# Three of four block pairs of a decoder layer's three projections by Strassen's scheme, and the queries' norm moved into the softmax scale

**Profiler page.** How to read it: one execution, slowest core, us unless ns; L and a number is a source line. 1 busy time by engine, 2 the same in 40 slices (tenths; PEclk the granted TensorE clock), 3 DMA queues, 4 the chain that set the end, 5 groups by cost and what they waited for, 6 DMA issues and landing times. The chain is left out here.

```text
span 1297.2 us, 18692 instructions
## 1 busy us (share of the span) xinstructions
PE 1254.9 (97%) x7252; PEld 778.2 (60%) x7252; DVE 628.3 (48%) x1076; ACT 405.1 (31%) x987; POOL 374.1 (29%) x427
## 2 busy tenths in 40 slices
PE   6999999999999999999999998999999999999995
PEld 5788888888888888874455454333333433333332
DVE  4224898989889898751122216422211222221225
ACT  4023636455563636431101124111111111111113
POOL 3256746647574844301100001700000000000011
PEclk9999999999999999999999998999999999999998
DMA  7794212212321213523253525699999999999996
GB/s 220 246 335 114 82 34 82 66 50 65 82 66 50 73 43 82 147 80 120 66 212 120 202 98 195 262 403 426 426 425 425 427 427 424 425 426 426 426 423 259
DMA packets 130858, 290.64 MB, mean 224 GB/s; under 512 B 6420, under 2 KB 109049, under 8 KB 112733
## 3 DMA queue, kind: packets, MB, share of 16 engines
q1 hardware_dynamic: 125168, 277.89, 56.6%
q0 software_dynamic: 3552, 8.20, 1.6%
q10 hardware_dynamic: 2061, 3.50, 0.8%
HBM read 269.32 MB, written 24.12 MB: 226 GB/s over the span
## 5 line engine op out<-in xcount | busy, mean ns | idle before, releaser
L2087 DVE TENSOR_SCALAR ee<-ee 128x256 f32<-128x256 f32 x32 | 10.1, 316 | 333.0 <-ACT ee L1974 333.0
L2066 POOL DMA_INDIRECT expert_out<-yy,row_at x30 | 29.5, 982 | 390.1 <-ACT yy L1960 385.5
L714 PE MATMUL bank<-h_sums,ring 128*128 128x256 f32 x384 | 92.2, 383 | 0.0
L714 PEld LDWEIGHTS bank<-h_sums,ring 128*128 128x128 f32 x384 | 71.8, 190 | 10.0
L1765 PE MATMUL bank<-x_rows,select 128*64 128x512 bf16 x416 | 62.8, 382 | 0.0
L714 PE MATMUL bank<-h_sums,weights_0hi 128*128 128x256 f32 x256 | 60.5, 379 | 0.0
L714 PE MATMUL bank<-h_mix,weights_0lo 128*128 128x256 f32 x256 | 58.7, 382 | 1.4 <-PEq L179 1.4
L724 PE MATMUL bank<-weights_0lo,h_mix 128*128 128x128 f32 x512 | 59.2, 276 | 0.0
L1361 PE MATMUL bank<-weights_2down,ring 128*128 128x512 f32 x128 | 57.1, 597 | 1.7 <-DVE weights_2down L1563 1.7
L1361 PE MATMUL bank<-x_rows,ring 128*128 128x512 f32 x128 | 55.2, 593 | 3.1 <-PEq L472 3.1
L724 PEld LDWEIGHTS bank<-weights_0lo,h_mix 128*128 128x128 f32 x512 | 57.9, 192 | 0.3
(11 more groups left out here) (385 smaller groups left out, 2647.0 us busy)
## 6 DMA issues: line engine op xcount, KB each, us to landing
weights_0lo<-in_w_gate_up SPq DMA_DIRECT2D x11, 2048.0 KB, 17.4
weights_0hi<-in_w_gate_up SPq DMA_DIRECT2D x11, 2048.0 KB, 21.8
weights_0down<-in_w_down SPq DMA_DIRECT2D x11, 2048.0 KB, 21.5
weights_1down<-in_w_down SPq DMA_DIRECT2D x11, 2048.0 KB, 22.6
weights_1lo<-in_w_gate_up SPq DMA_DIRECT2D x11, 2048.0 KB, 18.2
weights_1hi<-in_w_gate_up SPq DMA_DIRECT2D x11, 2048.0 KB, 22.6
weights_2lo<-in_w_gate_up SPq DMA_DIRECT2D x10, 2048.0 KB, 17.8
ring<-in_w_gate_up SPq DMA_DIRECT2D x10, 2048.0 KB, 22.2
```

The costliest lines, as they stand in the source:

```text
L714: mm = pe.matmul(bank[:, 0:HALF_T], w[:, k], h[:, k], start=(fresh and k == 0), stop=(k == HALF_K - 1), skip_group_check=True)
L2066: pool.indirect_dma_start(out=half_rows, out_offset=bass.IndirectOffsetOnAxis(ap=row_at[:, e:e + 1], axis=0), in_=yy[e % 2][:], in_offset= ...
L2087: st.link(dve.tensor_scalar(ee[q][:], ee[q][:], BIG, 1.0, ALU.min, ALU.add))
```

**Old kernel.**

| | before |
|---|---|
| time, median of 3 runs | 1300.7 us (1300.2 to 1300.74) |
| the profiled execution's own time | 1298.96 us |
| its span in the profile | 1297.2 us |
| TensorE busy | 1254.9 us (97% of the span) |
| VectorE, ScalarE, GpSimd busy | 628.3, 405.1, 374.1 us |
| mean granted clock of TensorE | 0.995 |
| landing of one block of 512 KB into the ring (`w_out`, `w_cq`, `w_co`) | 5.6, 3.6, 3.7 us (medians) |

**Task.**

```python
x = x + mix @ w_out                                   # 512x1024 @ 1024x1024
h = rms_norm(x, cross_norm)                           # x * rsqrt(mean(x^2) + eps) * gain
q = (h @ w_q).reshape(B, S, 4, 256)                   # 512x1024 @ 1024x1024
s = einsum('bqhd,bmhd->bhqm', q, k) * 256 ** -0.5     # k, v: from the normed memory
o = einsum('bhqm,bmhd->bqhd', softmax(s), v)
x = x + o.reshape(B, S, 1024) @ w_o                   # 512x1024 @ 1024x1024
x = x + hierarchical_moe(rms_norm(x, ffn_norm))       # 32 SwiGLU experts, top 2 of one group of 8
return rms_norm(x, final_norm)
```

**Change tried.** Blocks 0 and 1 of each projection stay as they were. The other six form three pairs. A pair's product (256 output features, 1024 input features, 512 tokens) is split in two along each of the three and computed from seven products of 128x512 weights on 256 tokens, instead of eight, by Strassen's scheme in Winograd's form. Four sums of weight quarters per pair are made by GpSimd in place and in a spare buffer, four sums of token quarters per projection by VectorE. VectorE reads each of the seven products from PSUM, 256 columns wide, and adds it where it belongs. The norm of the queries is now one number per token that multiplies the logits in the softmax (`scale_x`), so the sum of squares goes through TensorE as four columns. Weights load by pairs, when the pair before the last is done. Two of the experts' chunks (`gate_up_lo` of expert 1, `down` of expert 0), whose places the sums now use, load only after the last projection.

```diff
@@ -1271,7 +1271,11 @@
         x_t = sb("x_t", [P, KC, SEQ])
         h_rows, k_mem, v_mem, ring, x_rows = g["h_rows"], g["k_mem"], g["v_mem"], g["ring"], g["x_rows"]
         W1, W2 = g["weights"][1], g["weights"][2]
+        W0 = g["weights"][0]
         hg, q_x, o_x = over(W1[0], SEQ), over(W1[1], SEQ), over(W2[2], SEQ)
+        t_sums = [over(tile, HALF_T).rearrange("p (i k) t -> p i k t", i=4) for tile in (W0[0], W0[1], W1[0])]
+        spare = over(W0[2], P)
+        w_sums = [[spare[:, 12 * i + HALF_K * n:12 * i + HALF_K * (n + 1)] for n in range(3)] for i in range(2)]
         sq = o_x
         sc = [over(W2[0], MEM)[:, NT * i:NT * (i + 1)] for i in range(2)]
         pt = [over(W2[0], SEQ)[:, 2 * MT + MT * i:2 * MT + MT * (i + 1)] for i in range(2)]
@@ -1282,6 +1286,23 @@
         squares, squares_v = r[:, 0:P], r[:, P:2 * P]
         ss = sb("ss_c", [P, NT, KC])
         mean_s, ln_s, r_s, a_s = (sb(n, [P, NT]) for n in ("mean_s", "ln_s", "r_s", "a_s"))
+        ln_x, r_x, a_x, scale_x = (sb(n, [P, NT]) for n in ("ln_x", "r_x", "a_x", "scale_x"))
+
+        PAIRS = KC // 2
+        DENSE_ITEMS = 2 + 7 * (PAIRS - 1)
+        TURNED = [0, 1] + [k for p in range(1, PAIRS) for k in (2 * p + 1, 2 * p)]
+
+        def first_item(pair):
+
+            return DENSE_ITEMS * (pair // PAIRS) + (2 + 7 * (pair % PAIRS - 1) if pair % PAIRS else 0)
+
+        def items_of(pair):
+
+            return first_item(pair + 1)
+
+        def split_no(pair):
+
+            return pair // PAIRS * (PAIRS - 1) + pair % PAIRS - 1
 
         landed = g["ring_landed"]
         mm_done, evac = sem("c_block_mm"), sem("c_block_read")
...
-            def weights(n):
-                sp.wait_ge(mm_done, n - 3)
-                src = columns((g["w_out"], g["w_cq"], g["w_co"])[n // KC], n % KC)
-                sp.dma_start(ring[:, n % 4], src).then_inc(landed[n % 4], 16)
-
-            for n in range(4, 2 * KC):
-                weights(n)
-            load_gate_up(sp, g, 0, 0)
-            load_down(sp, g, 0, 0)
-            for n in range(2 * KC, 2 * KC + 4):
-                weights(n)
+            def weights(pair):
+                sp.wait_ge(mm_done, items_of(pair - 2))
+                for n in (2 * pair, 2 * pair + 1):
+                    src = columns((g["w_out"], g["w_cq"], g["w_co"])[n // KC], n % KC)
+                    sp.dma_start(ring[:, n % 4], src).then_inc(landed[n % 4], 16)
+
+            for pair in range(2, 6):
+                weights(pair)
+            load_chunk(sp, g, 0, 0, "gate_up_lo")
+            for pair in range(6, 8):
+                weights(pair)
             load_chunk(sp, g, 1, 1, "down")
-            load_chunk(sp, g, 1, 1, "gate_up_lo")
+            for pair in range(8, 10):
+                weights(pair)
+            load_chunk(sp, g, 0, 0, "gate_up_hi")
             sp.wait_ge(scores, XH)
             load_chunk(sp, g, 1, 1, "gate_up_hi")
-            for n in range(2 * KC + 4, 3 * KC):
-                weights(n)
+            for pair in range(10, 12):
+                weights(pair)
             load_chunk(sp, g, 2, 2, "gate_up_lo")
-            sp.wait_ge(mm_done, 3 * KC)
+            sp.wait_ge(mm_done, items_of(3 * PAIRS - 1))
+            load_chunk(sp, g, 1, 1, "gate_up_lo")
+            load_chunk(sp, g, 0, 0, "down")
...
+            def sums_of(pair):
+                a, b = ring[:, 2 * pair % 4], ring[:, (2 * pair + 1) % 4]
+                n = split_no(pair)
+                s_1, s_2, s_4 = w_sums[pair % 2]
+                low, high = slice(0, HALF_K), slice(HALF_K, KC)
+                if pair >= 2:
+                    pool.wait_ge(mm_done, items_of(pair - 2))
+                for block in (2 * pair, 2 * pair + 1):
+                    pool.wait_ge(landed[block % 4], 16 * (3 + block // 4 + 1))
+                pool.tensor_tensor(s_1, b[:, low], b[:, high], ALU.add).then_inc(w_summed, 1)
+                pool.wait_ge(w_summed, 4 * n + 1)
+                pool.tensor_tensor(s_2, s_1, a[:, low], ALU.subtract).then_inc(w_summed, 1)
+                pool.tensor_tensor(b[:, low], a[:, low], b[:, low], ALU.subtract).then_inc(w_summed, 1)
+                pool.wait_ge(w_summed, 4 * n + 2)
+                pool.tensor_tensor(s_4, a[:, high], s_2, ALU.subtract).then_inc(w_summed, 1)
...
+            sums_of(1)
+            add_squares(1)
+            sums_of(2)
+            add_squares(2)
+            add_squares(3)
+            sums_of(3)
+            for i in range(4, KC):
+                add_squares(i)
...
+            def product(pair, act, i):
+                n = split_no(pair)
+                dense = pair // PAIRS
+                a, b = ring[:, 2 * pair % 4], ring[:, (2 * pair + 1) % 4]
+                s_1, s_2, s_4 = w_sums[pair % 2]
+                t_1, t_3, t_2, t_4 = (t_sums[dense][:, u] for u in range(4))
+                quarter = token_quarters(act)
+                high = slice(HALF_K, KC)
+                w, h, w_set, t_set, fresh = ((a, quarter[0][0], 0, 0, True), (a[:, high], quarter[1][0], 0, 0, True),
+                                             (s_2, t_2, 2, 3, False), (b, t_3, 3, 2, True), (s_1, t_1, 1, 1, False),
+                                             (b[:, high], t_4, 0, 4, False), (s_4, quarter[1][1], 4, 0, False))[i]
+                if i == 0:
+                    block_in(2 * pair)
+                    block_in(2 * pair + 1)
+                if w_set:
+                    pe.wait_ge(w_summed, 4 * n + w_set)
+                if t_set:
+                    pe.wait_ge(t_summed, 4 * dense + t_set)
+                bank = bank_of(first_item(pair) + i)
+                for k in range(HALF_K):
+                    mm = pe.matmul(bank[:, 0:HALF_T], w[:, k], h[:, k], start=(fresh and k == 0), stop=(k == HALF_K - 1),
+                                   skip_group_check=True)
+                mm.then_inc(mm_done, 1)
...
+            whole(0, mix)
+            whole(1, mix)
+            for pair in range(1, PAIRS):
+                products(pair, mix, 0, 7)
+            whole(KC, hg, TURNED, hg_set)
             pe.wait_ge(sq_summed, KC - 1)
-            pe.matmul(psum[6][:], g["mean_d"][:], sq[:, 0], start=True, stop=True).then_inc(mean_mm, 1)
-            query(1)
-            query(2)
+            for t in range(NT):
+                mm = pe.matmul(psum[6][:, t:t + 1], sq[:, 0, t * P:(t + 1) * P], g["mean_d"][:, 0:1], start=True, stop=True)
+            mm.then_inc(mean_mm, 1)
+            whole(KC + 1, hg)
+            q = PAIRS + 1
+            products(q, hg, 0, 3)
             head_scores(0)
-            query(3)
+            products(q, hg, 3, 7)
             turn_probs(0)
-            query(4)
+            products(q + 1, hg, 0, 4)
             values(0)
             head_scores(1)
-            query(5)
+            products(q + 1, hg, 4, 7)
+            products(q + 2, hg, 0, 1)
             turn_probs(1)
-            query(6)
+            products(q + 2, hg, 1, 3)
             values(1)
             head_scores(2)
-            query(7)
+            products(q + 2, hg, 3, 7)
             turn_probs(2)
             head_scores(3)
             values(2)
 
             early, late = range(0, KC - 2), range(KC - 2, KC)
             first, second = 2 * KC, 2 * KC + 1
+            out = 2 * PAIRS
             block_in(first)
+            bank_of(first_item(out))
             pe.wait_ge(taken, 6)
-            dense_ks(first, o_x, early)
+            whole_ks(first, o_x, early, 0, KC - 1)
             turn_probs(3)
             block_in(second)
-            dense_ks(second, o_x, early)
+            bank_of(first_item(out) + 1)
+            whole_ks(second, o_x, early, 0, KC - 1)
             values(3)
             pe.wait_ge(taken, 8)
-            dense_ks(first, o_x, late).then_inc(mm_done, 1)
-            dense_ks(second, o_x, late).then_inc(mm_done, 1)
-            route_rows(0)
-            for n in range(2, KC):
-                dense(2 * KC + n, o_x)
-                route_rows(n - 1)
+            whole_ks(first, o_x, late, 0, KC - 1).then_inc(mm_done, 1)
+            whole_ks(second, o_x, late, 0, KC - 1).then_inc(mm_done, 1)
+            for pair in range(out + 1, out + PAIRS):
+                done = 2 * (pair - out - 1)
+                products(pair, o_x, 0, 2)
+                route_rows(done)
+                products(pair, o_x, 2, 5)
+                route_rows(done + 1)
+                products(pair, o_x, 5, 7)
+            route_rows(KC - 2)
...
-            act.activation(ln[:], psum[6][:], ACT.Ln, bias=eps[:, 0:1]).then_inc(squared, 1)
+            act.activation(ln_x[:], psum[6][:, 0:NT], ACT.Ln, bias=eps[:, 0:1]).then_inc(squared, 1)
             act.wait_ge(squared, KC + 1)
-            act.activation(r[:], ln[:], ACT.Exp, scale=-0.5).then_inc(squared, 1)
+            act.activation(r_x[:], ln_x[:], ACT.Exp, scale=-0.5).then_inc(squared, 1)
+            act.wait_ge(scale_set, 1)
...
```

(181 more changed lines are left out.)

12 lines of the change are left out of this document (5 added, 7 removed).

**Effect.** Change in run time: -1.1%.

The changed kernel takes 1286.22 us (median of 4 runs, 1285.39 to 1287.96) against 1300.53 us of the kernel before on the same chip (1300.2 to 1300.74): a ratio of 0.9892 with a 95% interval of 0.9875 to 0.9909, 14.3 us faster. The profiled execution took 1286.6 us, with a span of 1284.8 us.

The account below looks back on a forecast made before the run. TensorE was taken to set the pace in the cross phase: nine pairs gaining 1.5 us each, 13.7 us in all, less about 0.5 us for small waits and a tail, gave 1287.5 us, 8 times in 10 between 1285.5 and 1291.

Parts of the forecast that it names:

- The pace of a pair: Cross phase, TensorE: a pair goes from 13.75 us to 12.2 us, gaining 1.5 us, 13.7 us over nine pairs.
- The margin of 0.1 us a pair: Cross phase: seven products make 12.1 to 12.8 us; 12.2 was taken, as a steady stretch should be nearer the lower end.
- The sums off the path: Cross phase: GpSimd's weight sums fit in a pair's 12.2 us; VectorE's token sums lie under each projection's two whole blocks.
- The bound given for GpSimd's four sums: Cross phase, each pair: GpSimd's four sums cost at most 6.1 us, 1.52 us each.
- The small waits and the tail: Cross phase: waits for banks and sums, and a tail with two rows left to route, may cost about 0.5 us.
- The expert stage: After routing: TensorE is busy for all of 235 us, DMA moves 426 GB/s; the stage should start earlier, keep its length.
- the 12 us predicted: Routing window: two more 2 MB chunks at 358 GB/s delay the DMA queue some 12 us, before their data is needed.
- the opposite case that the prediction named: Expert stage: DMA queue never recovers 12 us, TensorE waits; with 4 us of weight-sum waits, 1304 us; slower had chance 0.04.

**Why the prediction was right, and where it missed.**

**The cause.** The kernel is 14.3 us faster because TensorE, which is hardly ever idle in this phase, streams seven products per pair of blocks where it streamed eight: a pair takes 12.09 us, three pairs 36.26 us where the six whole blocks took 41.20 us. Two runs show that no other part of the change brings a gain clear of the noise. With an eighth product, which nobody reads, put into each of the nine pairs the kernel took 1302.45 us against 1302.64 us of the kernel before on that chip, so the gain was gone to within 0.1%; with the norm moved into the softmax scale and no product saved, it took 1302.47 us.

**The pace of a pair.** The prediction put a pair at 13.75 us before and 12.2 us after and a gain of 1.5 us on each, 13.7 us in all; its own two figures differ by 1.55 us, which makes 13.95. The mechanism was right and the term too small: the traces show 4.94, 5.08 and 4.95 us for the three projections, 14.97 us in all or 1.66 us for a pair. The margin of 0.1 us a pair for stretches slower than the steady 1.73 us for a product wasn't needed: the trace shows no product that waits for a bank.

**The sums off the path.** That GpSimd's sums of weights and VectorE's sums of tokens lie beside the path held: no wait of TensorE names a sum, and with four extra sums by GpSimd in each pair, which made the sums 5 us later, the ratio to the kernel before was 0.9884, against 0.9892 and 0.9882 in two comparisons of the plain changed kernel. The bound given for GpSimd's four sums, at most 6.1 us a pair, was wrong in one place. In the first pair the four sums took 8.9 us (2.1 to 2.3 us each instead of 1.27), since VectorE makes its token sums at that time. They ended at 587.6 us, and the first product that needs one started at 597.3, so it cost nothing.

**The small waits and the tail.** The prediction set 0.5 us aside for small waits and for two rows left to route at the end of the phase. They weren't spent: the third projection with its two remaining router rows gains 4.95 us like the others, and routing is 0.2 us shorter. What did cost something wasn't in the sum. In the first profiled execution of the changed kernel the first 3.4 us of the phase ran at 0.57 of the clock, which goes with first two blocks that are 1.40 us longer. Two kernels without the seven products, one with only the norm moved and one with only the late loads, show the same (0.53 and 0.58), so the change isn't what brings it.

**The expert stage.** The prediction said that the stage would start earlier and keep its length. It starts 13.8 us earlier and takes 439.93 us from the first to the last expert's transposes, as before. The 4 MB that now load after the last projection delay the queue by 10.5 us, as the store of the rows behind them shows (landing 27.1 us after its issue, 16.6 before), near the 12 us predicted; the queue is empty again before the first reload of the stage (0 GB/s from 802 us on, the reload's issue at 805.94). The step missed at the end: "keep its length" doesn't hold for the last two experts. The last expert's second half of gate and up landed 37.2 us after its issue instead of 36.0, the down-projection of the expert before it 36.0 us instead of 34.8, and TensorE started with that one 0.13 us after it had landed, behind a gap of 0.8 us that the kernel before doesn't have. The stretch from the last expert's transposes to the end grew from 48.77 to 50.17 us, in a second trace to 51.8. So the opposite case that the prediction named, a DMA queue that never recovers the 12 us and makes TensorE wait in the expert stage, came true in small: the queue did recover, but TensorE waited for the last weights, and the end was 1.4 to 3.0 us longer. With the late loads alone, put into the kernel before, the same two loads landed 37.1 and 35.9 us after their issue and the end took 50.13 us, so the load order is the likely cause. That kernel's time was 1.0006 of the kernel before (0.9997 to 1.0016), which is too coarse to show 1.4 us; how the order acts on loads 400 us later is open.

**The sum.** 14.97 us from the pairs, 0.2 from routing, less 1.4 at the end and 1.4 at the halved clock, makes 12.4 us between the two profiled spans (1297.2 and 1284.8). The medians differ by 14.3 us, as the profiled execution of the kernel before, which had the full clock, was 1.6 us faster than its median (1298.96 against 1300.53) and that of the kernel after 0.4 us slower (1286.6 against 1286.22). Without the halved clock, which kernels with and without the products show, the sum is 13.8 us, inside the interval of the measured gain (11.8 to 16.3 us). That the forecast of 1287.5 us came so near 1286.22 is in part luck: a gain that was 1.27 us too small and an allowance of 0.5 us that wasn't needed met a loss of 1.4 us at the end that wasn't foreseen.

**What to carry to other kernels.**

Where TensorE is shown busy with no gap and the engines beside it are idle for half the time, a scheme that trades one product in eight for sums on idle engines pays nearly the product's full price (1.66 of 1.73 us a pair here); read the pace of the small products from a steady stretch of the same trace (1.73 us for four float32 matmuls on 256 tokens here) and multiply. Place the sums so that the first products of a group need none, which is what made 5 us of extra delay nearly free: with it the sums came 1.8 and 2.8 us after their pair's first product had started, and still before the third one, which needs them. Then look at the transfers whose place in SBUF the sums take: loads put off by the scheme can be harmless where they land and still come with later landings at the end of a queue that is nearly full.

**What the runs showed of the hardware.**

VectorE and GpSimd take turns on sums of two SBUF tiles. The timelines of VectorE and of GpSimd at the start of the cross phase in the kernel after:

```profile
578.66 1.23 DVE L1682 TENSOR_TENSOR weights_0lo<-x_rows 128x1024 f32<-128x1024 f32 x1 [0.32 <-PEq L472]
579.80 2.29 DVE L1674 TENSOR_TENSOR weights_0lo<-x_rows 128x1024 f32<-128x1024 f32 x1
...
602.71 0.42 DVE L1658 TENSOR_TENSOR x_t<-x_t,bank 128x256 f32<-128x256 f32 x1 [1.30 <-PE bank L1448]
```

```profile
578.75 2.26 POOL L1379 TENSOR_TENSOR weights_0down<-ring 128x512 f32<-128x512 f32 x1
581.09 2.13 POOL L1381 TENSOR_TENSOR weights_0down<-weights_0down,ring 128x512 f32<-128x512 f32 x1
...
601.58 1.26 POOL L1381 TENSOR_TENSOR weights_0down<-weights_0down,ring 128x512 f32<-128x512 f32 x1
602.80 1.27 POOL L1382 TENSOR_TENSOR ring<-ring 128x512 f32<-128x512 f32 x1
```

VectorE's first sum of 1024 elements a partition, which began before GpSimd's first, takes 1.23 us. After it, side by side, such a sum takes 2.29 us, and GpSimd's of 512 takes 2.1 to 2.3 instead of 1.27: each is longer by 0.9 to 1.1 us, a little less than the other's own time. VectorE's addition of a PSUM bank to an SBUF tile stays at 0.42 us beside GpSimd's sums, and these stay at 1.26 to 1.27. The Trainium skill, on the page "SBUF — State Buffer", says in "Who interferes with whom" that a VectorE instruction with two SBUF inputs contends with a GpSimd instruction that reads SBUF, and in "SBUF: two separate sides" that the loser is held for the whole instruction; the trace agrees, with 2.29 against 1.23 us, and with 0.42 us where one input is PSUM.

The expert stage runs nearer its DMA limit than the share of waits tells. The landing time of the second half of gate and up grows from 13.1 us at the first reload to 36.0 us at the last in the kernel before, where TensorE uses it 37.1 us after its issue (1220.36 to 1257.44), with 1.1 us to spare. The next load, the down-projection of the expert before the last, has only 0.2 us: it lands at 1261.6 us and its product starts at 1261.80. So a stage that shows no wait for a transfer has 0.2 us left at its end.
